# A two-layer encoder step: key and value tiles inside the heads' stage, one activation table for logarithm and exponential, attention softmax in halves

## The diff under test

In the heads' stage: tiles 10 and 11 stay ahead of group 0; tile 12 now stands between group 0 and group 1, tile 13 between the fourth and the fifth sum of squares, and tiles 14 and 15 after the eighth, right ahead of the output product. The plan, PE and ACT (`kv_copy`) have the same new order. ACT takes each head's exponential right after its logarithm, with a wait on its own logarithm, in place of all logarithms and then all exponentials.

One table: `preload_act_table_set("natural_log_exp_and_others")` at the start of every `norm`, after the first value copies, and ahead of the heads' stage.

The attention: the prompt's keys are turned after the second query unit and the sample's after the third, in place of after the fourth, and DVE copies them there. `prob` and `att` have a third place. Scores of all three tiles stand in a row, and maxima, exponentials, divisions and the waits between them go by halves (two heads). ACT copies the turned probabilities after all exponentials, and the product with the values waits for a half of tile 2's copies at a time. DVE's last low part of a weight unit moves from ahead of the maxima to after the divisions.

```diff
@@ chunk_plan @@
-        plan += [("kdt", "A")] * 3 + [("kv", "A")] * 11
-        plan += [("oss", "A")] * 8
+        plan += [("kdt", "A")] * 3 + [("kv", "A")] * 8
+        plan += [("oss", "A")] * 4 + [("kv", "A")] + [("oss", "A")] * 4 + [("kv", "A")] * 2
         plan += [("out", "V")] * 8
-        plan += [("wq", "V")] * 8 + [("kt", "V")] * 8 + [("pt", "A")] * 6 + [("ox", "V")] * 8 + [("wo", "V")] * 8
+        plan += [("wq", "V")] * 4 + [("kt", "V")] * 4 + [("wq", "V")] * 2 + [("kt", "V")] * 4 + [("wq", "V")] * 2
+        plan += [("pt", "A")] * 6 + [("ox", "V")] * 8 + [("wo", "V")] * 8
...
-        prob = view(ring, UP + 13312, 2, 4, MEM)
+        prob = view(ring, UP + 13312, 3, 4, MEM)
@@ PE @@
-                kv_unit(10, 6)
+                kv_unit(10, 2)
...
                     if g:
+                        kv_unit(12, 1)
                         pe.wait_ge(o_taken, 8 * l + 4)
...
                 for h in range(HEADS):
+                    if h == 4:
+                        kv_unit(13, 1)
                     pe.wait_ge(osq_ready, 8 * l + h + 1)
                     b = open_bank("oss")
                     close_bank(mm(ps[0:DV, b, 0:T], ones[0:DV, 0:DV], osq[0:DV, h, :], True, True))
+                kv_unit(14, 2)
...
+                    if i in (1, 2):
+                        turn_keys(i - 1)
...
-                    if t == 2:
-                        pe.wait_ge(ex_ready, 3 * l + 1)
...
+                        if t == 0:
+                            pe.wait_ge(dve_emptied, emptied("wq", 8 * l + 2 * h + 1))
+                        if t == 2 and h % 2 == 0:
+                            pe.wait_ge(ex_ready, 6 * l + h // 2 + 1)
...
                 scores(0)
                 scores(1)
+                scores(2)
                 turn_probs(0)
-                scores(2)
                 turn_probs(1)
                 turn_probs(2)
-                pe.wait_ge(act_emptied, emptied("pt", 6 * l + 5))
                 for d in range(KD):
+                    if d % 4 == 0:
+                        pe.wait_ge(act_emptied, emptied("pt", 6 * l + 4 + d // 4))
@@ ACT @@
             def norm(i, wait_tile, before={}, gains=None):
+                nc.scalar.preload_act_table_set("natural_log_exp_and_others")
...
                 value_copy(0)
+                nc.scalar.preload_act_table_set("natural_log_exp_and_others")
...
-                kv_copy(10, 6)
+                kv_copy(10, 2)
+                nc.scalar.preload_act_table_set("natural_log_exp_and_others")
...
                 for h in range(HEADS):
+                    if h == 4:
+                        kv_copy(13, 1)
                     b = take("oss")
                     f(osq[0:DV, h, :], ps[0:DV, b, 0:T], ACT.Ln, scale=1.0 / DV, bias=epsc[0:DV, 0:1]).then_inc(act_emptied, 1)
-                act.wait_ge(act_emptied, emptied("oss", 8 * l + 7))
-                for h in range(HEADS):
+                    act.wait_ge(act_emptied, emptied("oss", 8 * l + h))
                     f(osq[0:DV, h, :], osq[0:DV, h, :], ACT.Exp, scale=-0.5).then_inc(ors_ready, 1)
+                kv_copy(14, 2)
...
-                exps(0)
-                exps(1)
-                turn_copy(0)
-                exps(2)
-                turn_copy(1)
-                turn_copy(2)
+                for t in range(3):
+                    for g in range(2):
+                        exps(t, g)
+                for t in range(3):
+                    turn_copy(t)
@@ DVE @@
+                    if j in (3, 5):
+                        key_copies((j - 3) // 2)
                     if j in (1, 3, 5):
                         unit_lo()
...
+                maxima(0, 0)
+                maxima(0, 1)
+                divide(0, 0)
+                maxima(1, 0)
+                divide(0, 1)
+                maxima(1, 1)
+                divide(1, 0)
+                divide(1, 1)
+                maxima(2, 0)
+                maxima(2, 1)
+                divide(2, 0)
+                divide(2, 1)
                 unit_lo()
-                maxima(0)
-                maxima(1)
-                divide(0)
-                maxima(2)
-                divide(1)
-                divide(2)
```

More of the change, by code:

```diff
@@ L164, in layer_program @@
         drv = sb("drv", [P, 64])
[L165 removed]
+        att = sb("att", [P, 3, 16])
         epsc = sb("epsc", [P, 1])
@@ L919, in _, with turn_keys @@
                     close_bank(last)
+                def turn_keys(g):
+                    if g:
+                        pe.wait_ge(cache_in, 32 * (l + 1))
+                    for t in range(2):
+                        for q4 in range(2):
+                            b_ = open_bank("kt")
+                            for j_ in range(4):
+                                d_ = 4 * q4 + j_
+                                last_ = nc.tensor.transpose(ps[:, b_, P * j_:P * j_ + P],
+                                                            (ks if g else kp)[:, t, P * d_:P * d_ + P], ident[:, :])
+                            close_bank(last_)
                 for i in range(4):
@@ L1828, in _, with key_copies @@
                 dve.wait_ge(rstd_ready, 3 * l + 2)
+                def key_copies(g):
+                    for t in range(2):
+                        for q4 in range(2):
+                            b_ = take("kt")
+                            V.tensor_copy((kts if g else ktp)[:, 4 * q4:4 * q4 + 4, P * t:P * t + P],
+                                          ps[:, b_, :].rearrange("p (j m) -> p j m", m=P)).then_inc(dve_emptied, 1)
                 for j in range(8):
@@ L1831, in _ @@
                     V.tensor_tensor(qx[:, j, :], ps[:, b, 0:T], rstd[:, :], ALU.mult).then_inc(dve_emptied, 1)
+                    if j in (3, 5):
+                        key_copies((j - 3) // 2)
                     if j in (1, 3, 5):
                         unit_lo()
-                for g in range(2):
-                    for t in range(2):
-                        for q4 in range(2):
-                            b = take("kt")
-                            V.tensor_copy((kts if g else ktp)[:, 4 * q4:4 * q4 + 4, P * t:P * t + P],
-                                          ps[:, b, :].rearrange("p (j m) -> p j m", m=P)).then_inc(dve_emptied, 1)
@@ L1841, in maxima @@
[L1841 to L1848 removed]
+                def maxima(t, g):
+                    rows = TILES[t][1]
+                    dve.wait_ge(sc_ready, 6 * l + 2 * t + g + 1)
+                    bank = (6 if t == 1 else 4) + g
+                    m0 = 2 * g
+                    link(V.tensor_reduce(att[0:rows, t, m0:m0 + 2],
+                                         ps[0:rows, bank, :].rearrange("p (h m) -> p h m", m=MEM), AX.X, ALU.max))
+                    V.tensor_scalar(att[0:rows, t, 4 + m0:6 + m0], att[0:rows, t, m0:m0 + 2], -1.0 / 16, None,
@@ L1849, in maxima, with divide @@
                                     ALU.mult).then_inc(mx_ready, 1)
-                def divide(t):
+                def divide(t, g):
                     rows = TILES[t][1]
-                    dve.wait_ge(ex_ready, 3 * l + t + 1)
-                    link(V.reciprocal(att[0:rows, t % 2, 12:16], att[0:rows, t % 2, 8:12]))
-                    for h in range(4):
-                        ins_ = V.tensor_scalar(prob[0:rows, t % 2, h, :], prob[0:rows, t % 2, h, :],
-                                               att[0:rows, t % 2, 12 + h:13 + h], None, ALU.mult)
-                    ins_.then_inc(pr_ready, 1)
-                    dve.wait_ge(pr_ready, 3 * l + t + 1)
@@ L1861, in _ @@
-                unit_lo()
-                maxima(0)
-                maxima(1)
-                divide(0)
-                maxima(2)
-                divide(1)
-                divide(2)
+                    dve.wait_ge(ex_ready, 6 * l + 2 * t + g + 1)
+                    link(V.reciprocal(att[0:rows, t, 12 + 2 * g:14 + 2 * g], att[0:rows, t, 8 + 2 * g:10 + 2 * g]))
+                    for h in (2 * g, 2 * g + 1):
+                        ins_ = V.tensor_scalar(prob[0:rows, t, h, :], prob[0:rows, t, h, :],
+                                               att[0:rows, t, 12 + h:13 + h], None, ALU.mult)
```

30 lines of the change are left out of this document (12 added, 18 removed).

## The computation

```
h = rms_norm(x); split(h @ w_in)                # eight gated heads and one recurrence
o, s  = gated_recurrence(q, k, v, log_g, s0)    # per head, 96 values wide
o = o * rsqrt(mean(o*o) + eps) * gain * silu(r) # head_rms
x = x + concat(o_gla, o_hg, o_rg) @ w_out

k, v = mem_kv(mem_prompt)                       # prompt: 256 memory tokens, (m @ wk), (m @ wv)
                                                # sample: keys and values come from a cache
q = rms_norm(x) @ wq
s = q k^T / 16;  p = softmax(s);  x = x + (p v) @ wo        # 4 heads of 256

x = x + swiglu(rms_norm(x))                     # layer 0; in layer 1 two of eight experts
y = rms_norm(x)                                 # after both layers
```

## Baseline

| what | value |
|---|---|
| median of 3 runs | 1811.44 us |
| the 3 runs | 1811.44, 1811.26, 1819.94 us |
| time of the profiled execution | 1817.88 us |
| its span, first to last instruction | 1816.1 us |
| mean granted clock of TensorE | 0.966 of full |
| PE / PE weight loads / DVE / ACT / POOL busy | 95% / 85% / 61% / 52% / 6% |

### One profiled run, no edit

How to read it: one execution, slowest core, us unless ns; L and a number is a source line. 1 busy time by engine, 2 the same in 40 slices (tenths; PEclk the granted TensorE clock), 3 DMA queues, 4 the chain that set the end, 5 groups by cost and what they waited for, 6 DMA issues and landing times.

```text
span 1816.1 us, 32209 instructions
## 1 busy us (share of the span) xinstructions
PE 1731.2 (95%) x13408; PEld 1538.1 (85%) x13408; DVE 1109.4 (61%) x1222; ACT 945.3 (52%) x1075; POOL 101.4 (6%) x152
## 2 busy tenths in 40 slices
PE   7999999899999999989889999999999999999997
PEld 6788868799999677968788889899888989898885
DVE  5166225355544226622526878788787878878797
ACT  2344333354433133533335767677676767677665
POOL 3000020020000000021010000000000000000000
PEclk9999879899999999969998999999999999999999
DMA  8125334054555522434256999999899999989991
GB/s 205 53 95 176 121 112 163 24 170 163 163 151 177 97 84 91 148 124 128 93 175 238 369 315 365 366 307 367 296 369 304 368 311 363 367 310 365 308 369 54
DMA packets 356674, 400.60 MB, mean 221 GB/s; under 512 B 24892, under 2 KB 329688, under 8 KB 356584
## 3 DMA queue, kind: packets, MB, share of 16 engines
q1 hardware_dynamic: 345488, 381.58, 63.9%
q0 software_dynamic: 6176, 15.27, 2.3%
q10 hardware_dynamic: 4920, 2.43, 0.4%
HBM read 387.66 MB, written 11.58 MB: 220 GB/s over the span
## 4 chain that ended last, share of the span: by engine, by line
PE 88%; ACT 5%; DVE 4%; issue 1%; DMA 1%; DVEq 0%; ACTq 0%; SPq 0%
PE ps L662 87%; ACT ring L1167 1%; DVE w_lo L1973 1%; ACT w_hi L1167 1%; PE ps L1096 1%; ACT low L1167 1%; ACT L1167 1%; ACT kvw_hi L1167 1%; DVE dw_lo L1547 1%; DVE ring L1838 1%; DVE acc L2026 0%; DMA ring<-in_ffd_w_dram 0%; DMA ring<-in_x_sample_dram 0%; PE ps L960 0%; DVE att L1845 0%
## 5 line engine op out<-in xcount | busy, mean ns | idle before, releaser
L1973 DVE TENSOR_TENSOR w_lo<-ring,w_hi 128x2048 fp32r<-128x2048 f32 x264 | 603.4, 2291 | 87.5 <-ACT w_hi L1167 79.7
L1167 ACT ACTIVATE w_hi<-ring 128x2048 fp32r<-128x2048 f32 x264 | 504.4, 1913 | 112.9 <-PE ps L662 112.8
L662 PE MATMUL ps<-w_hi,hg_hi 128*96 128x256 f32 x1408 | 396.3, 281 | 4.7 <-DVE w_lo L1973 3.2
L662 PE MATMUL ps<-w_hi,hg_lo 128*96 128x256 f32 x1408 | 394.6, 280 | 0.0
L662 PE MATMUL ps<-w_lo,hg_hi 128*96 128x256 f32 x1408 | 393.8, 280 | 0.0
L662 PEld LDWEIGHTS ps<-w_hi,hg_hi 128*96 128x96 f32 x1408 | 228.3, 162 | 10.5 <-DVE w_lo L1973 4.2
L662 PEld LDWEIGHTS ps<-w_lo,hg_hi 128*96 128x96 f32 x1408 | 227.4, 162 | 4.9
L662 PEld LDWEIGHTS ps<-w_hi,hg_lo 128*96 128x96 f32 x1408 | 228.7, 162 | 0.0
L1547 DVE TENSOR_TENSOR dw_lo<-ring,dw_hi 128x2048 fp32r<-128x2048 f32 (+1 forms) x54 | 113.1, 2095 | 112.4 <-ACT dw_hi L1167 112.4
L1167 ACT ACTIVATE low<-ps 96x256 f32<-96x256 f32 (+6 forms) x162 | 62.9, 396 | 185.5 <-PE ps L662 174.8
L1167 ACT ACTIVATE dw_hi<-ring 128x2048 fp32r<-128x2048 f32 (+1 forms) x54 | 94.6, 1753 | 100.3 <-PE ps L662 85.2
(11 more groups left out here) (296 smaller groups left out, 2718.4 us busy)
## 6 DMA issues: line engine op xcount, KB each, us to landing
ring<-in_moe_w_dram SPq DMA_DIRECT2D x264, 1024.0 KB, 7.1
ring<-in_ffd_w_dram SPq DMA_DIRECT2D x22, 1024.0 KB, 5.2
ring<-in_ffd_w_dram SPq DMA_DIRECT2D x16, 704.0 KB, 4.3
ring<-in_w_in_dram SPq DMA_DIRECT2D x14, 768.0 KB, 4.3
ring<-in_w_in_dram SPq DMA_DIRECT2D x8, 1024.0 KB, 5.3
ring<-in_xa_wk_dram SPq DMA_DIRECT2D x8, 1024.0 KB, 5.4
ring<-in_xa_wv_dram SPq DMA_DIRECT2D x8, 1024.0 KB, 5.5
ring<-in_xa_wq_dram SPq DMA_DIRECT2D x8, 1024.0 KB, 4.8
```

The costliest lines, as they stand in the source:

```text
L662: return nc.tensor.matmul(out, lhsT, rhs, start=first, stop=last)
L1167: return nc.scalar.activation(out, in_, func, **kw)
L1973: V.tensor_tensor(view(w_lo, off, SLOT), view(ring, moe_slot(u) * SLOT, SLOT), view(w_hi, off, SLOT).bitcast(F32), ALU.subtract).then_inc( ...
```

## A guess before measuring

PE holds 88% of the chain, so time is won only where PE waits or its clock is halved. Terms 31.4 + 5.9 + 18.2 + 6.5 + 4.8 = 66.8 gave 1751.1 or 1744.6, forecast 1749 us, range 1738 to 1780.

## Measured

New time over old: 0.9761, so faster.

| what | before | after |
|---|---|---|
| median of the runs | 1811.38 us | 1772.38 us |
| the runs | 1811.26 to 1819.94 (4) | 1768.63 to 1774.71 (4) |
| ratio after / before, 95% interval | | 0.9761 [0.9741, 0.9781] |
| profiled execution, its span | 1817.88, 1816.1 us | 1772.85, 1771.1 us |
| mean granted clock | 0.966 | 0.983 |

The change makes the kernel faster by 39.0 us by the medians and by 45.0 between the two profiled executions. The forecast was 1749, with a range of 1738 to 1780: the direction and the range hold, the forecast itself is missed by 23 us. I start with the same view as before, the chain by engine, on the page of the changed kernel.

What follows compares the result with a forecast made beforehand.

Steps and rivals of the forecast that it cites:

- Heads' stage: Group 0 to output product: tiles cover PE's waits at full clock, product starts 15.7 us earlier a layer, 31.4 in both.
- a sign of being wrong: Heads' stage: windows at clock 0.50 in group 1 would show the prediction wrong.
- Attention: Key turns to product with the values: 19.2 us in place of 28.3, 9.1 a layer, 18.2 in both.
- Norms: First norm, start of layer 1 and last norm: table loads leave the path, 1.28, 1.78 and 1.78, sum 4.8 us.
- The clock behind them: After the three norm gaps: the clock may gain up to 6 us more, left to the range.
- Queues: POOL's stores and loads wait for tile 15, about 224; output weights land in 3.6 to 5.3 us, costed at nothing.
- Output weights late: Rival, output product: POOL's 4 MB delay output weights, landing 11 against 9.6; 9 us in both layers, 1758; chance 0.05.
- the clock did not stay down through the product: Rival, slower than before: clock falls at 200.3 and stays down through the output product, +124 us, 1873; chance 0.02.
- the change did what its text says: Rival that the change doesn't do what it says: excluded by the order of the instructions; no chance given.
- Output product at full clock: Output product: the clock need not recover inside it, 3.3 + 2.6 = 5.9 us won.
- the clock falls in the heads' stage anyway: Rival, heads' stage: half clock from 200.3 costs 18.7 us a layer; one layer 1768, both 1786; chance 0.20.
- the clock falls while the probabilities are turned: Rival, attention: transposes may count little, so the product with the values' 6.5 us stay lost, 1756 to 1760; chance 0.13.

Runs made afterwards that it cites:

- late stores: Changed kernel with POOL's cached-key, cached-value and head-state transfers issued at the last head output, key and value stores with the scores: 1754.73 us, ratio 0.9661.
- the attention alone: Kernel before with only the attention's part of the diff (key turns between query units, third place, halves): 1795.05 us, ratio 0.9889.
- halves of tiles: Kernel with late stores, half of a tile's 24 matmuls in the middle of each row of small matmuls; two runs: 1753.16 and 1754.26 us, ratios 0.9643 and 0.9656.
- a mixed row: Kernel with late stores, tiles 12 and 14 spread among the small matmuls of groups 0 and 1: 1821.23 us, ratio 1.0036.

## Review

### Why the prediction was right and wrong

**Heads' stage: right.** Forecast 30.0 us from group 0 to the output product, measured 29.73 in layer 0. The wait before group 1 is covered, the new wait ahead of tile 13 is 0.69 (forecast 0.9), a pair takes 0.9 (1.0), a sum of squares at full clock 0.54 (0.52). Layer 1 took 32.02, because the clock fell in group 1, which the prediction had named as a sign of being wrong.

**Attention: right.** 14.74 us from the first score to the product with the values, forecast 15.4; with the key turns 10 us a layer where 9.1 stood.

**Norms: right.** 4.8 forecast, 4.8 less wait measured. The clock behind them was left to the range; it gave about 1.8 and 2.6 us after the first two and took some of it back at the router, where it was halved for some 24 us (17 before).

**Queues: this step failed.** It said that POOL's stores and loads now wait for tile 15, at about 224, and then: "Loads landed in 3.6 to 5.3 us, so I cost them at nothing." Those landings come from a trace in which nothing else moved beside the output product. The rival *Output weights late* had the mechanism, with a chance of 0.05 and a price of 9 us, from three times 3.7. What the profile of before would have given is a rate: its own row of the heads' stage shows 280 GB/s with two of POOL's transfers in it. POOL's 4.54 MB (by the trace of the changed kernel) at such a rate are 16 us, longer than the 9.6 us that the three slots allow, and the fourth unit landed only after all four of POOL's large transfers. Measured: 17.4 us to landing, 8.14 and 7.58 us of waiting, and a halved clock behind each. Together these are the 21.8 us by which the product missed its term; 1749 and 21.8 make 1771, where 1772.4 was measured. The kernel without those transfers beside the product took 1754.7. That the range held is in part luck: it reached up to 1780 for a layer at half clock in the heads' stage, and the time came near its upper end by late weights, which the prediction put at 1758. Two rivals stayed away: the clock did not stay down through the product, so nothing got slower, and the change did what its text says.

**Output product at full clock: right in kind.** It starts at 1.00 and takes 38.6 us where no wait stops it, as forecast (41.96 less 3.3).

**Rival "the clock falls in the heads' stage anyway": in part true, and over-priced.** It fell in layer 1 of the changed kernel, and twice a layer with late stores. But it came back after 6.8 us each time, so a layer lost 2.3 to 5.3 us, not 18.7. The evidence against it, 1.00 all through the small matmuls, was one execution.

**Rival "the clock falls while the probabilities are turned": false in the change's trace, true in others.** It stayed at 1.00 in both layers there and with late stores, and fell in both with the attention alone and with halves of tiles. The 6.5 us of that term are thus not the change's own to keep. The Trainium skill says in TensorE: Matmul & The Clock Gate, Part 4, that transposes don't count as PE-busy the same way; that fits the trace of the attention alone (0.58 and 0.72 behind them) and not that of the change (1.00).

### What to carry to other kernels

When a compute stage is shortened or a wait is moved on one queue, list every transfer that will now start inside the next stage, add up its bytes, and divide by the rate that the trace shows with the queues full; compare that with the time that the buffer depth allows, not with the landing time of a quiet trace. Stores that nobody waits for can be put behind a later milestone for nothing. And a gain in clock that was seen in one execution is a chance, not a term: give it to the range, unless the work that makes the clock fall is gone.

### What was not expected of the hardware

The output weights got a small share of DMA. Of the unit asked for at 225.33, 384 KB took 13.5 us from issue to landing (3.7 in the trace of before, by its median), 29 GB/s, while the windows from 226 to 236 show some 370 GB/s in all. In the stretch of 190 to 260 us SP's queue moved 8448 packets for 4.20 MB, 0.5 KB each, and POOL's 1600 for 4.54 MB, 2.8 KB each; the four transfers of 1 MB have packets of about 4 KB (4 MB in the stretch's 1029 packets of 2 KB or more). SP's own issue was held up too: the issue of a unit's 128 KB took 1.59, 6.28 and 3.10 us for the fourth to the sixth unit, and 0.54 when quiet. The Trainium skill, DMA: Bandwidth & Descriptors, section on queues, rings and completion order, says that a DMA engine goes round its queues packet by packet. It is not shown that the profile's packets are those of that page, which by it typically hold several descriptors (pieces of a transfer). If a turn were one packet of 0.5 KB against one of 4 KB, SP would have a ninth, 41 GB/s, and 9.6 us for 384 KB (an estimate from that page's rule and these rows); at equal bytes it would be 2.1 us. The measured 13.5 is nearer to the first. No run here changed the packets' size, so this stays open.

The clock falls at rows of small matmuls without any gap in PE's records (0.81 over a stage of 35.06 us that PE was busy throughout), and not at the same ones in each execution: the program with halves of tiles had 3.4 and 0 us of halved clock in its two stages in one execution, and 0 and 10.2 in another.

Changing between small matmuls (64 rows, 32 columns) and a tile's (128 rows, 256 columns) cost about 0.17 us each time at full clock, so that a mixed row took more than twice as long as the two rows apart.
